# A first expert stage in tiles of chosen token-expert pairs, with conditioning slices and S5 pieces on a calendar by group of four experts

## The diff under test

Layer 0 now runs `SparseMoe` too, and the class `Moe` is gone. `SparseMoe` takes the side work: SyncE does its loads and stores at the head of each turn of its loop, DVE does its vector work in and after the step, and PE its products after the step's down product. A calendar by step replaces the one by expert: eight slices of a conditioning part in every three steps, with a partial sum added to `side_rows` in each step; three E pieces a step in steps 0 to 10; one pair of F halves and its product of taps in each of the steps 11 to 26. Small tiles of `SparseMoe` are folded into others (router weights, scores, shared rows, gain and bias of the norm), and several double buffers become single ones; this holds for both layers. The prefetch for the S5 layer is issued after the down product of the last step but one.

```diff
-        FIRST, N_SIDE, W_SIDE, TAPS_GROUP = 3, 7, 3, 4
+        N_SIDE, W_SIDE, LAG = 7, 3, 3
 class SideParts:
             def used_at(self, m):
                 n, y = divmod(m, SIDE)
-                return FIRST + SIDE * n + y // 2 * 2
+                return 1 + 3 * n + y // 3
             def sync(self, sp, i):
                 for m in range(RING, N_SIDE * SIDE):
-                    if self.used_at(m - RING) + 5 == i:
+                    if self.used_at(m - RING) + LAG == i:
                         sp.wait_ge(part_used, SIDE * W_SIDE + m - RING + 1)
                         self.load(sp, m)
...
             def vector(self, dve, i):
+                mine = self.slices(i - 1)
+                if not mine:
+                    return
+                w = W_SIDE + mine[0] // SIDE
+                dve.wait_ge(part_used, SIDE * W_SIDE + mine[-1] + 1)
+                if mine[0] % SIDE == 0:
...
+                    part_rows(dve, w, self.rows, 2, self.bias, 256).then_inc(part_ready, 1)
+                else:
+                    dve.wait_ge(part_ready, W_SIDE + i - 1)
+                    dve.tensor_tensor(self.rows[:, :], PS[:, 2, 256:512], self.rows[:, :], ALU.add).then_inc(part_ready, 1)
 class S5Build:
-            FIRST_F, E_AHEAD, F_AHEAD = 31, 4, 5
-            E_ITEMS = sorted(list(range(3, 31)) + [11, 15, 19, 23])
+            FIRST_F = 11
             def pieces(self, i):
-                return [e for e in range(32) if self.E_ITEMS[e] == i]
+                return range(min(3 * i, 32), min(3 * i + 3, 32))
+            def pair(self, i):
+                return i - self.FIRST_F if 0 <= i - self.FIRST_F < NAT else None
             def sync(self, sp, i):
+                x = i - LAG
+                if x < 0:
+                    return
+                for e in self.pieces(x):
                     sp.wait_ge(self.e_built, e + 1)
                     sp.dma_start(et_d[:, e // 2, e % 2 * 512:e % 2 * 512 + 512], self.ET[e % 3]).then_inc(self.e_stored[e % 3], 16)
                     if e + 3 < 32:
                         self.load_e(sp, e + 3)
...
+                m = self.pair(x)
+                if m is not None:
+                    sp.wait_ge(self.f_built, 2 * m + 2)
+                    sp.dma_start(f_d[:, m, :], self.FT[m % 2]).then_inc(self.f_stored[m % 2], 16)
...
             def vector(self, dve, i):
                 for e in self.pieces(i):
                     self.into_state(dve, e)
-                for f in self.halves(i):
-                    self.from_state(dve, f)
+                m = self.pair(i)
+                if m is not None:
+                    self.from_state(dve, 2 * m)
+                    self.from_state(dve, 2 * m + 1)
+            def tensor(self, pe, i):
+                m = self.pair(i)
+                if m is None:
+                    return
+                pe.wait_ge(self.f_built, 2 * m + 2)
+                pe.wait_ge(self.k_out, m + 1)
...
-        class Moe:
...
 class SparseMoe, sync:
                             for i in range(2, steps):
+                                if side:
+                                    s5.sync(sp, i)
+                                    side.sync(sp, i)
+                                    if i == 25:
+                                        side.gate(sp)
                                 if extra(i):
                                     continue
...
+                            sp.wait_ge(s["up"], 2 * last_pair)
+                            norm.sync(sp)
+                            if side:
+                                s5.sync(sp, steps)
+                                s5.into_stored(sp)
+                            if prefetch:
+                                sp.wait_ge(s["y"], 2 * steps - 2)
+                                for j in range(RING):
+                                    prefetch(sp, j)
+                            if side:
+                                s5.sync(sp, steps + 1)
+                                s5.finish(sp)
 SparseMoe, vector:
                             for i in range(steps):
                                 dve.wait_ge(s["slotsT"], i + 1)
+                                if side:
+                                    s5.head(dve, i)
...
                                 dve.wait_ge(s["silu"], i + 1)
+                                if side:
+                                    side.vector(dve, i)
...
                                     for x in (i + 3, i + 4):
                                         if x < steps:
                                             slots(x)
+                                if side:
+                                    s5.vector(dve, i)
 SparseMoe, tensor:
                                     mm.then_inc(s["y"], 1)
+                                if side:
+                                    side.tensor(pe, i)
+                                    s5.tensor(pe, i)
                             combine(steps - 1)
...
-        moes = [Moe(0)]
+        moes = [SparseMoe(0)]
...
-            moes[1].run()
+            moes[1].run(None, True)
```

More of the change, by code:

```diff
@@ L221, in part_bias, with part_product, part_rows @@
                 sp.dma_start(bias[r:P:32, :], t["ada_b"][l, part * D:(part + 1) * D].rearrange("(q n) -> q n", q=4)).then_inc(landed, 16)
-        def part_product(pe, bank, k, slot):
+        def part_product(pe, bank, k, slot, col=0, first=0, last=KD - 1):
             for q in range(4):
-                mm = pe.matmul(PS[32 * q:32 * q + 32, bank, 0:256], cs[:, k, :], slot[:, q * 256:q * 256 + 256],
-                               start=(k == 0), stop=(k == KD - 1), skip_group_check=True)
-            return mm
-        def part_rows(dve, w, rows, bank, bias):
-            return dve.scalar_tensor_tensor(rows[:, :], PS[:, bank, 0:256], 1.0 if PARTS[w][1] in (1, 4) else 0.0, bias[:, :], ALU.add, ALU.add)
+                mm = pe.matmul(PS[32 * q:32 * q + 32, bank, col:col + 256], cs[:, k, :], slot[:, q * 256:q * 256 + 256],
+                               start=(k == first), stop=(k == last), skip_group_check=True)
+            return mm
+        def part_rows(dve, w, rows, bank, bias, col=0):
+            return dve.scalar_tensor_tensor(rows[:, :], PS[:, bank, col:col + 256], 1.0 if PARTS[w][1] in (1, 4) else 0.0, bias[:, :], ALU.add, ALU.add)
         def part_store(sp, w, rows, stored):
@@ L1330, in used_at @@
                 n, y = divmod(m, SIDE)
-                return FIRST + SIDE * n + y // 2 * 2
-            def slices_at(self, n, x):
-                return [y for y in range(SIDE) if self.used_at(SIDE * n + y) == FIRST + SIDE * n + x]
+                return 1 + 3 * n + y // 3
             def sync(self, sp, i):
                 for m in range(RING, N_SIDE * SIDE):
-                    if self.used_at(m - RING) + 5 == i:
+                    if self.used_at(m - RING) + LAG == i:
                         sp.wait_ge(part_used, SIDE * W_SIDE + m - RING + 1)
                         self.load(sp, m)
-                n, step = divmod(i - FIRST - SIDE - 6, SIDE)
+                n, step = divmod(i - 4 - LAG, 3)
                 w = W_SIDE + n
                 if 0 <= n < N_SIDE and step == 0:
-                    sp.wait_ge(part_ready, w + 2)
+                    sp.wait_ge(part_ready, W_SIDE + 1 + 3 * (n + 1))
                     part_store(sp, w, self.rows, part_stored)
@@ L1347, in sync @@
                         part_bias(sp, w + 1, self.bias, part_bias_landed)
-                if 0 <= n < N_SIDE and step == (2 if n < N_SIDE - 1 else 1):
+                if 0 <= n < N_SIDE and step == 1:
                     sp.wait_ge(part_stored, 32 * (w + 1))
@@ L1359, in cleared, with slices @@
                 dve.memset(self.bias[:, :], 0.0).then_inc(part_ready, 1)
+            def slices(self, i):
+                return [m for m in range(N_SIDE * SIDE) if self.used_at(m) == i]
             def vector(self, dve, i):
[L1362 to L1365, removed]
+                mine = self.slices(i - 1)
[4 more added lines that the diff above has]
+                if mine[0] % SIDE == 0:
                     dve.wait_ge(part_bias_landed, 32 * (w + 1))
                     dve.wait_ge(part_stored, 32 * w)
[L1368 to L1374, removed]
+                    part_rows(dve, w, self.rows, 2, self.bias, 256).then_inc(part_ready, 1)
[3 more added lines that the diff above has]
+            def tensor(self, pe, i):
+                mine = self.slices(i)
+                for m in mine:
+                    n, y = divmod(m, SIDE)
+                    if m == mine[0]:
+                        pe.wait_ge(part_ready, W_SIDE + i)
+                    pe.wait_ge(part_landed[y % RING], 16 * SIDE // RING * n + 16 * (W_SIDE + y // RING + 1))
+                    part_product(pe, 2, y, self.ring[:, y % RING, :], 256, mine[0] % SIDE, mine[-1] % SIDE).then_inc(part_used, 1)
         class S5Build:
-            FIRST_F, E_AHEAD, F_AHEAD = 31, 4, 5
```

(113 more changed lines are left out.)

367 lines of the change are left out of this document (29 added, 338 removed).

## What the kernel has to compute

```python
def moe(h, router_w, router_bias, w_gate, w_up, w_down, s_gate, s_up, s_down):
    t = h.reshape(-1, dim)                                   # 256 rows of 1024
    scores = jax.nn.sigmoid((t @ router_w).astype(jnp.float32))          # 64 experts
    _, idx = lax.top_k(scores + router_bias.astype(jnp.float32)[None, :], TOP_K)   # 6
    w_sel = jnp.take_along_axis(scores, idx, axis=-1)
    w_sel = w_sel / jnp.sum(w_sel, axis=-1, keepdims=True) * ROUTED_SCALE
    gates = jnp.zeros((n_rows, N_EXPERTS), jnp.float32).at[jnp.arange(n_rows)[:, None], idx].set(w_sel)
    hidden = jax.nn.silu(jnp.einsum("td,edf->tef", t, w_gate)) * jnp.einsum("td,edf->tef", t, w_up)
    routed = jnp.einsum("tef,efd->td", hidden * gates[..., None].astype(hidden.dtype), w_down)
    shared = (jax.nn.silu(t @ s_gate) * (t @ s_up)) @ s_down
    return (routed + shared).astype(h.dtype).reshape(bsz, n_tok, dim)
```

## Where the time went without the edit

| what | value |
|---|---|
| median of three runs | 1389.19 us (1385.36 to 1391.27) |
| the profiled execution's own time | 1387.74 us |
| its span in the profile | 1386.0 us |
| busy over the span | PE 1184.8, DVE 800.5, ACT 441.0, POOL 182.9 us |
| first expert stage, first and last write of its hidden rows | 222.6 and 805.5 us |
| second expert stage, first and last write of its hidden rows | 1035.6 and 1361.7 us |
| all that DMA moved in 200 to 800 us | 180.29 MB, mean 300 GB/s |
| of it, gates sent to all partitions | 64 x 128 KB |
| indirect loads of extra experts (all in the second stage) | 29.94 MB |

### One profiled run, no edit

The page is one execution under the profiler, slowest core; times in us unless marked ns, Lnnn a source line. Parts: engine busy times, 40 slices in busy tenths (PEclk is TensorE's granted clock), DMA queues, the critical chain, the costliest instruction groups (busy, mean ns, idle before and its releaser), DMA issues. The chain is left out here.

```text
span 1386.0 us, 25542 instructions
## 1 busy us (share of the span) xinstructions
PE 1184.8 (85%) x10572; PEld 980.3 (71%) x10572; DVE 800.5 (58%) x1359; ACT 441.0 (32%) x634; POOL 182.9 (13%) x184
## 2 busy tenths in 40 slices
PE   5878749999999999999999958559498766799994
PEld 1856749888898889889989947549475444466662
DVE  6634358778887878788878863653542211123324
ACT  1533334333333333333333331553222111122221
POOL 2000010000000000000000020000113333365551
PEclk9879979999999999999999979869789888899998
DMA  9756347899999999888886759566369999978983
GB/s 362 292 189 219 122 140 276 280 327 344 332 322 310 334 334 352 281 291 285 282 290 235 251 176 312 224 236 226 125 251 409 409 409 408 406 281 314 336 294 132
DMA packets 160734, 394.91 MB, mean 285 GB/s; under 512 B 29208, under 2 KB 72568, under 8 KB 158208
## 3 DMA queue, kind: packets, MB, share of 16 engines
q1 hardware_dynamic: 139904, 363.66, 73.8%
q0 software_dynamic: 20736, 29.94, 5.9%
HBM read 416.56 MB, written 21.43 MB: 316 GB/s over the span
## 5 line engine op out<-in xcount | busy, mean ns | idle before, releaser
L296 PE MATMUL PS<-moe_mod_HThl,moe_up_h 128*128 128x256 f32 x1040 | 297.8, 286 | 1.3 <-DVE moe_up_l L1639 1.3
L297 PE MATMUL PS<-moe_mod_HThl,moe_up_h 128*128 128x256 f32 x1040 | 294.3, 283 | 0.0
L298 PE MATMUL PS<-moe_mod_HThl,moe_up_l 128*128 128x256 f32 x1040 | 294.3, 283 | 0.0
L296 PEld LDWEIGHTS PS<-moe_mod_HThl,moe_up_h 128*128 128x128 f32 x1040 | 199.4, 192 | 12.8 <-issue 8.9
L297 PEld LDWEIGHTS PS<-moe_mod_HThl,moe_up_h 128*128 128x128 f32 x1040 | 199.5, 192 | 1.2
L298 PEld LDWEIGHTS PS<-moe_mod_HThl,moe_up_l 128*128 128x128 f32 x1040 | 199.5, 192 | 0.0
L1639 DVE TENSOR_TENSOR moe_up_l<-raw,moe_up_h 128x2048 fp32r<-128x2048 f32 x65 | 148.3, 2283 | 6.4 <-ACT moe_up_h L1628 6.4
L1628 ACT ACTIVATE moe_up_h<-raw 128x2048 fp32r<-128x2048 f32 x65 | 123.5, 1902 | 12.7 <-DMA raw<-in_exp_w_down 12.7
L1644 DVE TENSOR_TENSOR moe_down_l<-raw,moe_down_h 128x1024 fp32r<-128x1024 f32 x65 | 79.6, 1225 | 66.4 <-ACT moe_down_h L1632 66.4
L1632 ACT ACTIVATE moe_down_h<-raw 128x1024 fp32r<-128x1024 f32 x65 | 68.8, 1059 | 146.5 <-PE PS L298 146.5
L296 PE MATMUL PS<-moe_down_h,moe_hid_h 128*128 128x512 f32 x260 | 102.0, 392 | 0.0
(11 more groups left out here) (488 smaller groups left out, 2384.1 us busy)
## 6 DMA issues: line engine op xcount, KB each, us to landing
raw<-in_exp_w_gate SPq DMA_DIRECT2D x72, 512.0 KB, 5.5
raw<-in_exp_w_up SPq DMA_DIRECT2D x72, 512.0 KB, 6.6
raw<-in_exp_w_down SPq DMA_DIRECT2D x72, 512.0 KB, 8.1
side_slices<-in_ada_w SPq DMA_DIRECT2D x56, 512.0 KB, 8.4
moe_tile<-in_exp_w_gate SPq DMA_DIRECT2D x56, 512.0 KB, 8.3
moe_tile<-in_exp_w_up SPq DMA_DIRECT2D x56, 512.0 KB, 9.3
moe_tile<-in_exp_w_down SPq DMA_DIRECT2D x56, 512.0 KB
part_slices<-in_ada_w SPq DMA_DIRECT2D x18, 512.0 KB, 6.7
```

The source lines that it names most:

```text
L296: pe.matmul(out, ah, bh, start=start, stop=False, skip_group_check=True)
L297: pe.matmul(out, ah, bl, start=False, stop=False, skip_group_check=True)
L298: return pe.matmul(out, al, bh, start=False, stop=stop, skip_group_check=True)
```

## On the chip

The kernel now needs 6.3% more time.

The changed kernel takes 1477.29 us (median of 10 runs, 1474.9 to 1482.41) against 1388.28 us for the kernel before: a ratio of 1.0633, interval 1.0605 to 1.0661. It is 6.3% slower. I had forecast 1396 us, in a range of 1340 to 1445 us.

The account below looks back on a forecast made before the run. First stage: DMA bytes bound the early steps, PE's wait for F pairs those from step 14. Terms 290 + 66 + 240 + 10 = 606 us against about 610, tail 5 to 10 us longer; forecast 1396 us, range 1340 to 1445.

Parts of the forecast that it names:

- PE time would go and bytes stay: First expert stage: sparse steps need 10.0 us of PE each, 280 us for 28; about 200 MB still move.
- steps 2 to 10 at 25 us each: First stage, early steps: weights, slices and three E pieces take 25 us at 408 GB/s, more like 28 at the mixed rate.
- the sum: First expert stage after the change: 290 + 66 + 240 + 10 = 606 us, against about 610 before.
- The start: First stage before step 2: set-up (35 us) and the first loads, within the 290 us before step 11 starts.
- PE would wait for the F pair at each step's end: First stage from step 14: PE waits for DVE's pair, 18 to 19 us a step, 240 us in all.
- The 8 us: End of each step from step 14: 5.4 us of DVE building the pair, with copies before and taps behind.
- A tail longer by 5 to 10 us: After the first stage's steps: S5 prefetch and last stores come at the very end, adding 5 to 10 us.
- The way to the other side: Layer 0 has few extra experts, DMA holds 400 GB/s: five 15 us steps fall away, about 1330 us; faster 0.42.

## Afterwards

### Why the prediction was wrong

**What the outcome was due to.** The change takes 6.3% more time because it swaps a stage that PE filled for one that DMA mostly bounds, and then puts waits into it that keep even DMA idle. The dearest is in steps 11 to 26: PE multiplies the taps of an F pair (two halves that DVE builds for the S5 layer) at the end of the very step in which DVE only begins to build it. PE waited 99 us in 16 waits for this. With that product moved one step back, and nothing else, the kernel took 1415.57 us instead of 1477.29; with the side loads also issued first, the same move was worth 84 us (1452.73 to 1368.89). The kernel before had that distance: it built the two halves in two items and multiplied in the next, and PE was never held up there by DVE. Its trace of the product of taps, with all idle time of the engine (products and weight loads) before it:

```profile
L1551 PE MATMUL PS<-G,moe_mod_HT x256: 272/273/297, 520.4 to 797.6; 128*32 128x128 f32 x128
...
  issue: 1.1, 3
```

The second cause is the order of issue: conditioning slices and a small bias (two loads of 4 KB) issued behind the wait for the E pieces. Slices first alone gave 25 us and the bias two turns ahead alone 23 us. With all three edits, the taps one step later among them, the kernel took 1351.01 us, 2.8% less than before.

**That PE time would go and bytes stay: right.** I said that sparse steps need 10 us of PE each and that some 200 MB must still be moved. PE's busy time in the stage fell from 583 to 367 us, more than the 280 us of bare steps, since the side products and a lower clock come on top; the changed kernel moved 201 MB from 200 us to the end of the stage. The extra experts came to 29.94 MB, as assumed.

**The step that failed: steps 2 to 10 at 25 us each.** I had counted 10.1 MB a step (weights, slices and three E pieces) and divided by 408 GB/s, the rate of a stretch of the second stage that loads weights alone. The first stage before the change, which mixes weights with slices and E pieces as the new one does, ran at 333 GB/s with a share of 0.99. I gave 28 us a step for that rate, but 10.1 MB at 333 GB/s is 30 us, and the sum took the 25 us. The start was right: the hidden rows of step 2 were written 66 us into the stage, counted from 200 us, where the sum had 65. The nine steps from there to the write of step 11 took 288 us (32.0 us each) where I had 225. They moved 95.3 MB at 331 GB/s. Of the 63 us that were missing, 16 to 22 us were late slices and bias: every kernel with either issued earlier took 266 to 272 us for these nine steps. The rest is some 5 MB more than I had counted and, above all, a rate below 408 GB/s: with all three edits DMA still moved only 355 GB/s there at a share of 0.98. That bytes are what counts was shown by taking seven eighths out of most slices and E inputs: the nine steps fell to 211 us, and bytes and time both by 27%.

Why the rate is lower stays open. It is not low all the time; two neighbouring stretches of the kernel with all three edits read (the last two columns are DMA's share and GB/s):

```profile
420.00:440.00 20.00, 12.54 (x145) 8.07 (x146) 13.39 (x30) 2.37 (x5) 0.87 (x1) 0.74 0.92 302
440.00:460.00 20.00, 4.88 (x37) 2.38 (x35) 4.31 (x11) 1.28 (x3) 11.10 (x12) 0.78 1.03 410
```

No run here separates which transfers make the slow stretches.

**That PE would wait for the F pair at each step's end: right, and the step was mis-sized.** I had 8 us on top of the 10 us and said 18 to 19 us a step; steps 12 to 26 mostly took 20.3 us (mean 20.8). The 8 us were right: in one such step it took 8.4 us from the end of the down product (643.75 us) to the end of the taps (652.18 us), 6.5 us of it PE's wait. What was missing is the clock: in this half of the stage the mean granted clock was 0.80, that is, PE ran part of the time at 1.2 instead of 2.4 GHz, and the up product behind a pause took 5.27 us instead of 3.59. With the taps moved one step back the mean clock there was 0.88 and the up product mostly took 3.66 us. From the write of step 11 to that of step 27 the changed kernel took 330.5 us, against the 306 us of my sum for steps 11 to 26. The Trainium skill says in "TensorE: Matmul & The Clock Gate", section "Part 1: The HAM clock gate", that the clock follows how busy PE has recently been; the traces agree (mean clock 1.00 in the stage before with PE always busy, 0.80 here).

**A tail longer by 5 to 10 us: right.** It was 5.7 us.

**The way to the other side** (few extra experts in layer 0, and DMA at 400 GB/s) did not occur: the extra experts were exactly as many bytes in both stages, and DMA moved 331 GB/s.

**The range.** My sum stood at about 1392 us. With the nine early steps as measured it gets 63 us more and with the later steps as measured another 24, about 1479 us against 1477 measured: these two terms hold the whole miss. The mixed rate of the stage before, rightly divided, would have added 47 us and given about 1440 us, at the edge of my range, and the lower clock brings it to about 1464 us, outside. What is then left is less than the late slices and bias cost, which the calendar in the diff shows and which I never priced. That it would be slower had 0.44 against 0.42 for faster, so the direction is no credit to the forecast.

### What to carry to other kernels

When work is moved off the engine that bounds a stage, ask which engine each piece of side work will wait for now, and keep the distance between its maker and its user. The kernel before multiplied the taps one item after DVE had built the pair and lost nothing; the new calendar put both at the end of the same step, and the product then cost the whole time of building. One step of distance was worth 62 to 84 us here. On a queue that is issued in order, put small loads that somebody soon needs ahead of the waits and of the large transfers, and price a stage that becomes DMA-bound at the rate measured with its own mix (331 to 361 GB/s here), not at that of its largest transfers (408 GB/s). Then do that division again: mine was wrong by 2 us a step.

### What the runs showed of the hardware

Repairs that fill the same idle DMA time do not add up: two that each gave 15 to 16 us in the early steps gave 20 us together. Repairs of waits that hide one another give more together than alone: moving the taps (62 us) and swapping the loads (25 us) gave 108 us together, because in steps 14, 17 and 20 the late loads had been hidden behind the wait for the pair. A pause of 6.5 us in a step of 20 us costs PE also the speed of what comes after it: 64 products went from 3.59 to 5.27 us, and came back to 3.66 us in most steps once the pause was gone. A DMA share near 1 does not fix the rate: at shares of 0.98 to 1.03 the same kernel's rate was 356, 361 and 410 GB/s in different stretches.
